# Expert weights: the extra buffer joins the ring, and ten units travel as copies of two, four, three and one

## The diff under test

`extra` is no longer a buffer of its own at the end of the memory but the seventh slot of `ring`, right behind slot 5. The order of the ten buffers from unit 22 on is new: first the two in `arena`, then four of the ring, then three (slots 4 and 5 and the extra one), then the one made of halves. So a round is a copy of two, of four, of three and of one unit, and there are seven rounds (units 22 to 91). Units 92 and 93 then come in one copy, 94 and 95 one by one as before. The host lays the weights out to suit.

```diff
-RUNS = [(i + j, n) for i in range(STEADY, 82, 10) for j, n in ((1, 4), (5, 2), (7, 2))]
+RUNS = [(i + j, n) for i in range(STEADY, 92, 10) for j, n in ((0, 2), (2, 4), (6, 3))] + [(92, 2)]
...
-        ring = sb("ring", SLOTS * UNIT)
+        ring = sb("ring", (SLOTS + 1) * UNIT)
+        extra = ring[:, SLOTS * UNIT:]
...
-        extra = sb("extra", UNIT)
...
-            return (ring, i * UNIT) if i < SLOTS else {SLOTS: (arena, 4096), SLOTS + 1: (arena, 0), XSLOT: (extra, 0)}[i]
+            return (ring, i * UNIT) if i < SLOTS else {SLOTS: (arena, 4096), SLOTS + 1: (arena, 0), XSLOT: (ring, SLOTS * UNIT)}[i]
...
-        LATER = [XSLOT, R0, R1, LSLOT, ASLOT, SLOTS + 1, SLOTS, TSLOT, GSLOT, SLOTS + 2]
+        LATER = [SLOTS + 1, SLOTS, R0, R1, LSLOT, ASLOT, TSLOT, GSLOT, XSLOT, SLOTS + 2]
...
-                    sp.dma_start(extra[:, :], units[NDENSE][0]).then_inc(loaded[XSLOT], 16)
+                    sp.dma_start(extra, units[NDENSE][0]).then_inc(loaded[XSLOT], 16)
```

## The computation

```python
xe = h[bidx, idx]                                # 16 experts, 32 tokens each
hg = jnp.einsum('becd,edf->becf', xe, w_gate)    # 1024 x 1024 for each expert
hu = jnp.einsum('becd,edf->becf', xe, w_up)
y = jnp.einsum('becf,efd->becd', jax.nn.silu(hg) * hu, w_down)
```

## Where the time went without the edit

| | before |
|---|---|
| median of 3 runs | 1575.73 us (1575.03 to 1576.47) |
| the profiled execution: time | 1576.07 us |
| the profiled execution: span | 1573.9 us |
| TensorE matmul, busy | 1395.2 us (89%) |
| chain that ended last | PE 77%, DMA 18%, DVE 3% |
| of it, DMA into `ring` from the expert weights | 17% |
| DMA over the whole span | 396.56 MB, mean 252 GB/s |

### Profiler output for the unedited kernel

The page is one execution under the profiler, slowest core; times in us unless marked ns, Lnnn a source line. Parts: engine busy times, 40 slices in busy tenths (PEclk is TensorE's granted clock), DMA queues, the critical chain, the costliest instruction groups (busy, mean ns, idle before and its releaser), DMA issues.

```text
span 1573.9 us, 24213 instructions
## 1 busy us (share of the span) xinstructions
PE 1395.2 (89%) x10282; PEld 1121.5 (71%) x10282; DVE 809.3 (51%) x1634; ACT 313.9 (20%) x777; POOL 29.9 (2%) x51
## 2 busy tenths in 40 slices
PE   9999999999999999999999999999987644456557
PEld 7889999998888799999988888888743212222113
DVE  6847657879667556678796678823320000000000
ACT  1332022220024520222200343331211000001000
POOL 0000000000002000000000012000000000000000
PEclk9999999999999999999999999999999777788889
DMA  9625415766434054157676104256899999999998
GB/s 392 241 81 199 176 54 214 288 261 267 168 140 188 27 211 164 55 227 283 254 269 230 76 1 134 114 151 256 356 395 436 431 420 434 429 439 426 420 429 341
DMA packets 43308, 396.56 MB, mean 252 GB/s; under 512 B 15937, under 2 KB 19777, under 8 KB 22209
## 3 DMA queue, kind: packets, MB, share of 16 engines
q1 hardware_dynamic: 41728, 393.53, 62.1%
q10 hardware_dynamic: 1472, 1.49, 0.3%
HBM read 392.38 MB, written 2.63 MB: 251 GB/s over the span
## 4 chain that ended last, share of the span: by engine, by line
PE 77%; DMA 18%; DVE 3%; ACT 1%; SPq 1%; issue 1%; ACTq 0%; DVEq 0%
PE pb L570 32%; DMA ring<-in_w_experts 17%; PE pb L1261 12%; PE pb L1225 11%; PE pb L1132 5%; PE pb L670 4%; PE pb L732 3%; PE pb L1165 3%; PE pb L1310 2%; PE pb L1038 1%; PE pb L1336 1%; PE pb L1083 1%; SPq L1938 1%; PE pb L972 1%; PE pb L774 1%
## 5 line engine op out<-in xcount | busy, mean ns | idle before, releaser
L570 PE MATMUL pb<-hT,ring 128*128 128x256 f32 x768 | 173.2, 382 | 0.2 <-DVE arena L3536 0.2
L570 PE MATMUL pb<-ring,hT 128*32 128x512 f32 (+1 forms) x688 | 92.0, 645 | 79.9 <-DMA ring<-in_w_experts 78.7
L570 PEld LDWEIGHTS pb<-hT,ring 128*128 128x128 f32 x768 | 143.6, 190 | 24.9 <-issue 5.9
L3696 DVE SCALAR_TENSOR_TENSOR side<-side,pb 128x256 f32<-128x256 f32 x16 | 6.7, 421 | 253.5 <-ACT side L2002 253.5
L570 PEld LDWEIGHTS pb<-ring,hT 128*32 128x32 f32 (+1 forms) x688 | 27.0, 127 | 136.2 <-DMA ring<-in_w_experts 88.1
L2002 ACT ACTIVATE arena<-pb 128x512 f32<-128x512 f32 (+5 forms) x121 | 52.5, 455 | 266.4 <-PE pb L570 85.7
L2002 ACT ACTIVATE side<-pb 128x256 f32<-128x256 f32 (+2 forms) x58 | 23.1, 407 | 399.4 <-PE pb L570 383.3
L570 PE MATMUL pb<-ring,side 128*32 128x256 f32 (+1 forms) x640 | 39.9, 398 | 42.3 <-DMA ring<-in_w_experts 37.3
L3709 DVE TENSOR_TENSOR side<-pb,rstd 128x256 f32<-128x256 f32 x15 | 6.4, 425 | 114.9 <-PE pb L570 114.9
L570 PE MATMUL pb<-arena 128*64 128x128 f32 (+4 forms) x464 | 61.0, 331 | 2.2 <-ACT arena L2002 1.6
L570 PEld LDWEIGHTS pb<-ring,side 128*32 128x32 f32 x640 | 19.8, 117 | 59.8 <-DMA ring<-in_w_experts 41.5
(11 more groups left out here) (538 smaller groups left out, 2626.1 us busy)
## 6 DMA issues: line engine op xcount, KB each, us to landing
ring<-in_w_dense SPq DMA_DIRECT2D x85, 2048.0 KB, 7.6
ring<-in_w_experts SPq DMA_DIRECT2D x18, 2048.0 KB, 25.1
arena<-in_w_experts SPq DMA_DIRECT2D x6, 4096.0 KB, 40.6
ring<-in_w_experts SPq DMA_DIRECT2D x6, 4096.0 KB, 43.0
extra<-in_w_experts SPq DMA_DIRECT2D x9, 2048.0 KB, 45.0
arena<-in_w_experts SPq DMA_DIRECT2D x6, 2048.0 KB, 18.0
cons<-in_w_experts SPq DMA_DIRECT2D x9, 1024.0 KB, 45.3
arena<-in_w_experts SPq DMA_DIRECT2D x9, 1024.0 KB, 41.4
```

Of the source, the lines that this page charges most:

```text
L570: return nc.tensor.matmul(o, l, r, start=st, stop=sp)
```

## On the chip

Run time stayed within half a per cent, up by 0.18%.

The changed kernel takes 1579.45 us (median of 11 runs, 1578.38 to 1580.60), the kernel before 1576.33 us (11 runs beside it, 1575.03 to 1577.80). The ratio is 1.0018, with a 95% interval of 1.0010 to 1.0026: slower by 0.18%, some 3 us.

The account below looks back on a forecast made before the run. The prediction took the weight stream to bound the expert stage: 1575.7 us, less 1.6 for a better rate, plus 0.6 for the end, gave 1574.7 us, range 1571.5 to 1577.5; no queue gap was expected.

Parts of the forecast that it names:

- The weight stream bounds the expert stage, and its queue does not run dry: Expert stage from 1150 us: DMA busy at 400 to 480 GB/s up to the last slice; new order leaves no gap.
- A better rate from joined copies, 1.6 us: Last seventeen newly joined units: 2.4 us saved by landing times, 0.8 us by slices; 1.6 us taken.
- the slower pace of the last 19 units: Landings from 1473.70 to 1568.28 us: 4.978 us a unit against 4.895 in joined rounds; single copies about 5.01 us each.
- The end, 0.6 us: Last gate and up pair lands in one piece, leaving TensorE two units instead of one; 0.6 us charged.
- The row that it took for two units at TensorE's fast pace: In the end term: 32 matmuls in 3.69 us at fast pace, against 16 in 3.56 us at slow pace.
- The stated way to a slower kernel: At the end, TensorE meets the last pair slowly, adding 3.6 us with no rate won: 1579.3 us; chance of slower 0.12.

## Afterwards

### Why the prediction was wrong

**The main cause.** The change made the kernel some 3 us slower because two copies near the end hold their units back until the whole copy has landed, and TensorE then ends later than the weights let it: the copy of units 88 to 90 (the down rows of the last expert but one and the last expert's first gate and up unit) and the copy of units 92 and 93 (the last expert's last two gate and up units). With these five units loaded one by one again and all else of the change kept, the kernel took 1575.96 us, 0.9993 (0.9983 to 1.0002) of the kernel before; the whole change took 1579.45 us, 1.0018 (1.0010 to 1.0026). Either copy suffices: with only the copy of three undone it took 1580.44 us, with only the pair undone 1579.37 us.

**The weight stream bounds the expert stage, and its queue does not run dry: right up to the end.** The DMA engines were busy in every slice up to the last of the weights, and the rate from 1200 to 1500 us was 431 GB/s after 430. (The slices before read 378 to 486 GB/s up to the last two, not 400 to 480.) But in the changed kernel TensorE waits for no load after 1542.8 us, so its end is set by TensorE.

**A better rate from joined copies, 1.6 us: mis-sized, there was none.** The prediction took the slower pace of the last 19 units, 94.6 us and not 93.0, for the price of single copies. But the last weights came in at about 1568.6 us after the change and at 1568.28 us before, with four copies in the place of eleven for units 82 to 93; only 91 travels as two halves in both. From 1500 to 1560 us, where these loads land, the DMA moved 425 GB/s before and 426 after; from 1200 to 1480 us it had moved 431 and 432. So the rate is lower there with joined copies as well: copies of 2 MB queued one behind the other already ran as fast as the joined ones. In the Trainium skill, the page DMA: Bandwidth & Descriptors, section Bandwidth, lists 341 GB/s for a transfer of 1 MB and 425 GB/s for one of 16 MB, both issued by GpSimd. Here SyncE issues, and the trace has no such gap between 2 MB and the joined sizes. Why the rate is lower near the end was not tested; the 94.6 us also hold the last 6 us, in which the busy share of the DMA engines falls (0.25 from 1564 to 1568 us).

**The end, 0.6 us: the step that failed.** The prediction looked at the last pair alone, called it two units instead of one, and let most of it vanish in the 10 us in which the last two units land. (The row that it took for two units at TensorE's fast pace, 3.69 us for 32 matmuls, is one unit of down rows at the slow one: the granted clock was 0.50 from 1376 to 1380 us. Two gate and up units at the fast pace took 3.64 us, from 1494.71 us on, so the size of the term did not suffer.) The profiled span grew by 4.7 us and the median by some 3 us; with nothing won in the rate, those 3 us are what the end cost, not 0.6. Three things were missed.

First, the copy before the pair. Unit 88 used to be begun at 1534.0 us, on its own landing; in a copy of three it could be begun only at 1542.8 us, when unit 90 was in. In the Trainium skill, the page DMA: Bandwidth & Descriptors, section Why a DMA increments its semaphore by 16 and not by 1, says that only the full count means that all data has landed and that a count between tells not which bytes have. The trace is in line with it: the copy was in at 1542.66 us, and the first matmul on any of its units began 0.14 us later.

Second, the filler. Before each of the last expert's last three gate and up units TensorE does 2.8 us of matmuls that nobody reads. Before the change, 1.9 us of a unit and 2.8 us of filler fitted the 5 us between two landings up to 0.2 us of waiting. After it TensorE waited for none of these units, and three fillers, 8.3 us, lay on the path. With the filler left out of the changed kernel it took 1577.80 us, 1.0007 (0.9998 to 1.0015): 1.65 of the 3 us. The busy share of TensorE, 89% in both pages, doesn't tell filler from work; the line does.

Third, the clock. TensorE's granted clock has two levels, 2.4 and 1.2 GHz, and a mean between them holds some of each. In the changed kernel TensorE waited 4.0 us for the copy of three; units 88 and 89 then took 6.50 us for 64 matmuls at a mean of 0.55 of full speed. With units 88 to 90 loaded one by one and the pair kept they took 3.66 us, so by this difference 2.8 us of the changed kernel's path go to the low clock. That run met it later: it waited 3.4 us for the pair, the mean was 0.70 from 1556 to 1560 us, and the pair's first unit took 3.28 us instead of 1.92. In the Trainium skill, the page TensorE: Matmul & The Clock Gate, section HAM oscillation — how this bites in real kernels, describes matmuls that start at the low clock after each wait for a load. These two waits agree, but not every wait here does: in the kernel before, after 3.2 us of waiting for a load, two units from 1494.71 us on took 3.64 us at the full clock.

Of the three, only the filler was taken out by itself; how the rest of the loss divides between late units and low clock was not separated.

**The stated way to a slower kernel,** the pair met at the slow pace and a unit's 3.6 us whole on the end, 1579.3 us, has about the time that was measured, but that is luck: in the changed kernel the pair met TensorE at its fast pace, 1.92 us a unit, and with the pair loaded as two copies the kernel stayed at 1579.37 us, since the copy of three had put TensorE behind already.

### What to carry to other kernels

Where a stream of loads sets the pace, joining loads that are large already may win no rate, as here with 2 MB each, and it delays each unit but the last of a copy. In the middle of the stream that cost nothing here (0.9993 of the kernel before with all joined copies up to unit 87 kept); at the end, where few loads follow, it was paid. So let the last copies get finer, not coarser: here the last five units one by one gave 3.5 us back. And look for filler work before changing when data arrives: here 2.8 us of it fitted into steps of 5 us between landings, and it stayed when the waits went. Taking it out is no full cure either: the wait for the pair came back, and after it two units took 5.34 us and not 3.8.

### What the runs showed of the hardware

The DMA does not stop all at once. In the last stretch of weights the mean busy share of the 16 engines (next to last number; the last is GB/s) fell in the kernel before as follows:

```profile
1556.00:1560.00 4.00, 3.79 (x22) 1.15 (x20) 0.00 (x0) 0.00 (x0) 0.00 (x0) 1.00 1.00 414
1560.00:1564.00 4.00, 2.61 (x30) 1.24 (x30) 0.84 (x2) 1.11 (x3) 0.00 (x0) 1.00 0.77 314
1564.00:1568.00 4.00, 3.73 (x109) 2.65 (x100) 1.05 (x3) 0.66 (x2) 0.00 (x0) 1.00 0.25 99
```

In the changed kernel the share was 0.74 and 0.22 in the last two of these windows. SyncE had issued the last load at about 1538 us before and 1535 us after, so no further load was queued. In windows of 2 us the share was still 0.97 from 1560 to 1562 us before and 0.94 after, so the last landing, at 1568.28 us before and about 1568.6 us after, came some 6 us after the share began to fall. The view gives a mean, so it does not tell whether some engines had ended while others still worked; whether a better rate earlier would have moved the last landing was not tested.
